# Input transposed tile by tile with its norm, and weights loaded one stage earlier

### Which function is being tuned?

```python
def reference(x, c, ctx, c_ctx, w_mod, b_mod, norm1_g, w_in, ...):
    s_lat, s_ctx = silu(c), silu(c_ctx)
    h_ctx = ctx
    for layer in range(DEPTH):                       # DEPTH = 2
        need_ctx_out = layer < DEPTH - 1
        mod_l = split((s_lat @ w_mod[layer] + b_mod[layer])[:, None, :], 6)
        mod_c = split(s_ctx @ w_mod[layer] + b_mod[layer], 6)
        ul = modulate(rms_norm(x, norm1_g[layer]), mod_l[0], mod_l[1]) @ w_in[layer]
        uc = modulate(rms_norm(h_ctx, norm1_g[layer]), mod_c[0], mod_c[1]) @ w_in[layer]
        y_l, y_c = token_mixers(ul, uc, ...)         # mLSTM, SSD, windowed attention, concatenated
        x = x + mod_l[2] * (y_l @ w_out[layer])
        x = x + mod_l[5] * (square(relu(modulate(rms_norm(x, norm2_g[layer]), mod_l[3], mod_l[4])
                                        @ w_up[layer])) @ w_down[layer])
        if need_ctx_out:
            ...                                      # the same for h_ctx, with mod_c
    return x
```

### Which lines change?

- Layer 0's modulation: groups 0 to 3 are computed after the second token tile is transposed; groups 4 to 11 between the key projections of mLSTM. Input blocks have five buffers, and each tile is normed once it is transposed; the meetings "mod" and "x" are gone.
- The gate weights and the first mLSTM weights (wg, mw) are loaded ahead of the gates stage, for layer 1 at the end of layer 0's feed-forward; wbc, wxs and wzs of SSD in the mLSTM stage; the key and value columns of attention in the SSD stage, into wbc. Attention computes keys and values of all tiles first, then the queries.
- The feed-forward weights take columns of yT's first eight rows, token columns that the output projection has read, and slabs 0 and 1 are loaded while it runs; wd is laid out in two halves.
- The wait for the residual's stores moves from the meeting "norm1" into the gates stage; two memsets move from GpSimd to VectorE.

```diff
...

-    RW.cur = 0
-    bm = RW.take("bm", [128, 48], F32)
-    g12 = RW.take("g12", [128, 16], F32)
-    wm = [RW.take(f"wm{i}", [128, 8, 512], BF16) for i in range(2)]
-    RW.cur = 0
-    xin = [RW.take(f"xin{i}", [128, D], F32) for i in range(3)]
+    bm = RC.take("bm", [128, 48], F32)
+    g12 = RC.take("g12", [128, 16], F32)
+    wg = RC.take("wg", [128, 8, 32], BF16)
+    wbc = RC.take("wbc", [128, 8, 256], BF16)
+    wm = [RY.place(f"wm{i}", [128, 8, 512], BF16, i * 8192) for i in range(2)]
+    xin = [RY.place(f"xin{i}", [128, D], F32, 16384 + i * 4096) for i in range(5)]
...
-    wbc = RW.take("wbc", [128, 8, 256], BF16)
...
-    wa = RW.take("wa", [128, 8, 768], BF16)
+    wa = RW.take("wa", [128, 8, 512], BF16)
...
-    wu = [RY.take(f"wu{i}", [128, 8, 512], BF16) for i in range(2)]
-    wd = [RY.take(f"wd{i}", [128, 4, 1024], BF16) for i in range(2)]
-    hid = [RY.take(f"hid{i}", [128, 4, 512], BF16) for i in range(2)]
-    rl = [RY.take(f"rl{i}", [128, 512], F32) for i in range(2)]
+    wu = [yT[:, 0:8, i * 1024:i * 1024 + 512] for i in range(2)]
+    wd = [yT[:, 0:8, i * 1024 + 512:i * 1024 + 1024] for i in range(2)]
+    hid = [RY.place(f"hid{i}", [128, 4, 512], BF16, 8 * NT * 2 + i * 4096) for i in range(2)]
+    rl = [RY.place(f"rl{i}", [128, 512], F32, 8 * NT * 2 + 8192 + i * 2048) for i in range(2)]
...
+    def pe_mod0(pe, fg, b):
+        pe.wait_ge(*at(f"ld_wm0{fg % 2}", fg))
+        if fg >= 2:
+            pe.wait_ge(*at("mod_add", 0, fg - 2))
+        pe_mod(pe, 0, fg, wm[fg % 2], ps[b + fg % 2])
...
             mm.then_inc(*sig("m_K", l, u))
+            if l == 0 and u >= 3 and u % 2 == 1:
+                pe_mod0(pe, 4 + (u - 3) // 2, 4)
...
     def a_units(l):
...
-        return [(ti, f) for ti in range(5) for f in (range(5) if ti > 0 or l < DEPTH - 1 else range(1))]
+        return [(ti, 0) for ti in range(5)] + [(ti, f) for ti in out_tiles(l) for f in range(1, 5)]
...
-            if u + 1 == len(units) or units[u + 1][0] != ti:
+            if f == 0:
...
-            pe.wait_ge(*at(f"ld_wd{sl % 2}", l, sl))
+            pe.wait_ge(*at(f"ld_wd{sl % 2}", l, sl, 1))
...
-            mm = pe.matmul(ps[4 + i % 3][:, 0:n], lhsT=wd[sl % 2][:, fc, c * 128:(c + 1) * 128], rhs=hid[s % 2][:, fc, 0:n], start=fc == 0, stop=fc == 3)
+            mm = pe.matmul(ps[4 + i % 3][:, 0:n], lhsT=wd[sl % 2][:, 4 * (c // 4) + fc, (c % 4) * 128:(c % 4 + 1) * 128], rhs=hid[s % 2][:, fc, 0:n], start=fc == 0, stop=fc == 3)
...
-        for fg in range(12):
-            pe.wait_ge(*at(f"ld_wm0{fg % 2}", fg))
-            if fg >= 4:
-                pe.wait_ge(*at("mod_add", 0, fg - 4))
-            pe_mod(pe, 0, fg, wm[fg % 2], ps[fg % 4])
-        meet(pe, "pe", "mod")
-        for tb in range(NB):
-            pe.wait_ge(*at(f"ld_x{tb % 3}", tb))
-            for hf in range(2):
-                i = 2 * tb + hf
-                if i >= 4:
-                    pe.wait_ge(*at(f"x_cp{hf}", tb - 2))
-                for j in range(4):
-                    k = hf * 4 + j
-                    tr = pe.transpose(out=ps[i % 4][:, j * 128:(j + 1) * 128], in_=xin[tb % 3][:, k * 128:(k + 1) * 128], identity=ident_f)
-                tr.then_inc(*sig("x_tr", tb, hf))
-        meet(pe, "pe", "x")
+        for i, (s0, n, _) in enumerate(TILES):
+            for tb in range(s0 // 128, (s0 + n) // 128):
+                pe.wait_ge(*at(f"ld_x{tb % 5}", tb))
+                for hf in range(2):
+                    q = 2 * tb + hf
+                    if q >= 4:
+                        pe.wait_ge(*at(f"x_cp{hf}", tb - 2))
+                    for j in range(4):
+                        k = hf * 4 + j
+                        tr = pe.transpose(out=ps[q % 4][:, j * 128:(j + 1) * 128], in_=xin[tb % 5][:, k * 128:(k + 1) * 128], identity=ident_f)
+                    tr.then_inc(*sig("x_tr", tb, hf))
+            if i == 1:
+                for fg in range(4):
+                    pe_mod0(pe, fg, 6)
+            if i >= 1:
+                if i >= 3:
+                    pe.wait_ge(*at("n_ln", 0, 1, i - 3))
+                pe_n_sum(pe, 0, 1, i - 1, ps[4 + (i - 1) % 2])
+        pe.wait_ge(*at("n_ln", 0, 1, 2))
+        pe_n_sum(pe, 0, 1, 4, ps[4])
         for l in range(DEPTH):
-            if l == 0:
-                pe_norm(pe, l, 1)
...
+        dve.wait_ge(*at("st_xs", l, 4))
...
+        if l == 0:
+            for fg in range(4, 12):
+                dve_mod_add(dve, 0, fg, ps[4 + fg % 2], bm)
+            dve_mod_end(dve, 0, g12, 1)
...
+        for g in range(2):
+            dve.memset(BTz[g][:], 0.0).then_inc(*sig("s_zb", l, g))
...
+            if ti == 1:
+                dve.wait_ge(*at("s_z0", l))
...
-        for fg in range(12):
-            dve_mod_add(dve, 0, fg, ps[fg % 4], bm)
-        dve_mod_end(dve, 0, g12)
-        meet(dve, "dve", "mod")
-        for tb in range(NB):
-            dve.tensor_copy(out=xT[:, 0:4, tb * 128:(tb + 1) * 128], in_=ps[(2 * tb) % 4][:, :].rearrange("p (a t) -> p a t", a=4))._wait_ge(*at("x_tr", tb, 0)).then_inc(*sig("x_cp0", tb))
-        meet(dve, "dve", "x")
+        for i, (s0, n, _) in enumerate(TILES):
+            for tb in range(s0 // 128, (s0 + n) // 128):
+                dve.tensor_copy(out=xT[:, 0:4, tb * 128:(tb + 1) * 128], in_=ps[(2 * tb) % 4][:, :].rearrange("p (a t) -> p a t", a=4))._wait_ge(*at("x_tr", tb, 0)).then_inc(*sig("x_cp0", tb))
+            if i == 1:
+                for fg in range(4):
+                    dve_mod_add(dve, 0, fg, ps[6 + fg % 2], bm)
+                dve_mod_end(dve, 0, g12, 0)
+                dve.wait_ge(*at("mod_g", 0, 0))
+            if i >= 1:
+                dve_n_tile(dve, 0, 1, i - 1)
+        dve_n_tile(dve, 0, 1, 4)
...
-        meet(act, "act", "mod")
-        for tb in range(NB):
-            act.copy(out=xT[:, 4:8, tb * 128:(tb + 1) * 128], in_=ps[(2 * tb + 1) % 4][:, :].rearrange("p (a t) -> p a t", a=4))._wait_ge(*at("x_tr", tb, 1)).then_inc(*sig("x_cp1", tb))
-        meet(act, "act", "x")
+        for i, (s0, n, _) in enumerate(TILES):
+            for tb in range(s0 // 128, (s0 + n) // 128):
+                act.copy(out=xT[:, 4:8, tb * 128:(tb + 1) * 128], in_=ps[(2 * tb + 1) % 4][:, :].rearrange("p (a t) -> p a t", a=4))._wait_ge(*at("x_tr", tb, 1)).then_inc(*sig("x_cp1", tb))
+            act_n_sq(act, 0, 1, i)
+            if i >= 1:
+                act_n_rs(act, 0, 1, i - 1, ps[4 + (i - 1) % 2])
+                act_n_h(act, 0, 1, i - 1)
+        act_n_rs(act, 0, 1, 4, ps[4])
+        act_n_h(act, 0, 1, 4)
...
+    def pool_wm0(pool, fg):
+        if fg >= 2:
+            pool.wait_ge(*at("mod_mm", 0, fg - 2))
+        pool.dma_start(out=wm[fg % 2][:], in_=wmod_v[0][:, :, fg * 512:(fg + 1) * 512]).then_inc(*dma(f"ld_wm0{fg % 2}", fg))
+
+    def pool_mw(pool, l):
+        pool.dma_start(out=wg[:, :, 0:16], in_=win_v[l][:, :, OFF_MLI:OFF_MLI + 16]).then_inc(*dma("ld_wg", l, 0))
+        pool.dma_start(out=wg[:, :, 16:32], in_=win_v[l][:, :, OFF_DT:OFF_DT + 16]).then_inc(*dma("ld_wg", l, 1))
+        pool.dma_start(out=mw[0][:], in_=win_v[l][:, :, 512:1024]).then_inc(*dma("ld_mw0", l, 0))
+        pool.dma_start(out=mw[1][:], in_=win_v[l][:, :, 1024:1536]).then_inc(*dma("ld_mw1", l, 0))
...
     def pool_att(pool, l):
-        pool.dma_start(out=wa[:, :, 512:768], in_=win_v[l][:, :, OFF_AQ + 512:OFF_AQ + 768]).then_inc(*dma("ld_wak", l))
-        for m in range(4):
-            for g in range(2):
-                a, b = OFF_AQ + g * 256 + m * 64, m * 128 + g * 64
-                pool.dma_start(out=wa[:, :, b:b + 64], in_=win_v[l][:, :, a:a + 64]).then_inc(*dma("ld_wa", l, 2 * m + g))
+        pool_perm(pool, l, wa, OFF_AQ, "ld_wa")
...
-        pool.dma_start(out=mw[0][:], in_=win_v[l][:, :, 512:1024]).then_inc(*dma("ld_mw0", l, 0))
-        pool.dma_start(out=mw[1][:], in_=win_v[l][:, :, 1024:1536]).then_inc(*dma("ld_mw1", l, 0))
...
+        if l == 0:
+            for fg in range(6, 12):
+                pool_wm0(pool, fg)
...
+            if s == 0:
+                pool.dma_start(out=wbc[:], in_=win_v[l][:, :, OFF_XBC + 512:OFF_XBC + 768]).then_inc(*dma("ld_wbc", l))
+            if s >= ns - 2:
+                pool.wait_ge(*at("m_Q", l, ns - 1))
+                pool_perm(pool, l, wxs, OFF_XBC, "ld_wxs", 2 * (s - ns + 2), 2 * (s - ns + 3))
...
+        pool.wait_ge(*at("m_O", l, ns - 1))
+        pool_perm(pool, l, wzs, OFF_Z, "ld_wzs")
...
     def pool_ssd(pool, l):
         rev, off, ends = s_order(l)
-        pool.dma_start(out=wbc[:], in_=win_v[l][:, :, OFF_XBC + 512:OFF_XBC + 768]).then_inc(*dma("ld_wbc", l))
-        for m in range(4):
-            for g in range(2):
-                a, b = OFF_XBC + g * 256 + m * 64, m * 128 + g * 64
-                pool.dma_start(out=wxs[:, :, b:b + 64], in_=win_v[l][:, :, a:a + 64]).then_inc(*dma("ld_wxs", l, m, g))
-        for m in range(4):
-            for g in range(2):
-                a, b = OFF_Z + g * 256 + m * 64, m * 128 + g * 64
```

(101 more changed lines are left out.)

6 lines of the change are left out of this document (removed).

### Where does the old version spend its time?

How to read it: one execution, slowest core, us unless ns; L and a number is a source line. 1 busy time by engine, 2 the same in 40 slices (tenths; PEclk the granted TensorE clock), 3 DMA queues, 4 the chain that set the end, 5 groups by cost and what they waited for, 6 DMA issues and landing times.

```text
span 3143.0 us, 42553 instructions; the slowest of 8 cores (3109.1 to 3143.0 us)
## 1 busy us (share of the span) xinstructions
PE 2389.9 (76%) x14650; PEld 1239.4 (39%) x14650; DVE 1664.1 (53%) x2830; ACT 1281.3 (41%) x2232; POOL 575.2 (18%) x546
## 2 busy tenths in 40 slices
PE   1428665776467889999997487758666778999998
PEld 1316443443231335555543354434333123444444
DVE  0242575555484346566665436646557434666665
ACT  0353565445368442111114436634555754211112
POOL 1001122335380000000000021142547200000000
PEclk9859897888799999999998799979878999999999
DMA  9722001300302315444202310040003222213112
GB/s 144 224 61 40 14 1 11 24 1 1 47 5 37 121 23 84 66 74 79 41 14 81 73 28 1 1 34 1 1 1 48 41 107 36 45 29 50 31 27 108
DMA packets 150332, 145.77 MB, mean 46 GB/s; under 512 B 58668, under 2 KB 120236, under 8 KB 149872
## 3 DMA queue, kind: packets, MB, share of 16 engines
q0 software_dynamic: 124208, 83.56, 19.8%
q1 hardware_dynamic: 25920, 59.49, 5.4%
HBM read 200.37 MB, written 26.21 MB: 72 GB/s over the span
## 4 chain that ended last, share of the span: by engine, by line
PE 56%; DVE 13%; ACT 11%; issue 10%; DMA 6%; POOL 5%; DVEq 1%; POOLq 0%; ACTq 0%; SPq 0%
PE ps L957 15%; PE ps L944 14%; PE ps L926 6%; PE ps L679 5%; DMA W_wm<-w_mod 2%; ACT X_PTa L1734 2%; PE ps L552 2%; PE ps L895 2%; POOL X_C L1805 1%; DVE X_qTa L1346 1%; ACT W_sW L1648 1%; DVE W_ntmp L1071 1%; ACT H_hT L1490 1%; ACT X_mh L1607 1%; ACT H_hT L1477 1%
## 5 line engine op out<-in xcount | busy, mean ns | idle before, releaser
L957 PE MATMUL ps<-Y_hid,Y_wd 128*128 128x512 bf16 (+1 forms) x2304 | 494.8, 371 | 24.2 <-DVE X_xT L1434 24.2
L944 PE MATMUL ps<-H_hT,Y_wu 128*128 128x512 bf16 (+1 forms) x2304 | 486.6, 370 | 23.0 <-DMA Y_wu<-w_up 23.0
L1761 ACT ACTIVATE Y_rl<-ps 128x512 f32<-128x512 f32 (+1 forms) x288 | 164.6, 573 | 738.0 <-PE ps L944 726.0
L1434 DVE SCALAR_TENSOR_TENSOR X_xT<-ps,C_modp,X_xT 128x512 f32<-128x512 f32 (+1 forms) x576 | 405.2, 719 | 70.7 <-PE ps L957 34.2
L1417 DVE TENSOR_TENSOR Y_hid<-Y_rl 128x512 bf16<-128x512 f32 (+1 forms) x288 | 190.3, 663 | 338.6 <-ACT Y_rl L1761 338.1
L944 PEld LDWEIGHTS ps<-H_hT,Y_wu 128*128 128x128 bf16 x2304 | 227.1, 99 | 271.1 <-issue 26.7
L957 PEld LDWEIGHTS ps<-Y_hid,Y_wd 128*128 128x128 bf16 x2304 | 225.4, 99 | 269.4 <-issue 34.8
L926 PE MATMUL ps<-Y_yT,W_wo 128*128 128x512 bf16 (+1 forms) x864 | 181.9, 373 | 9.7 <-DVEq L396 9.7
L1734 ACT ACTIVATE X_PTa<-ps 128x1024 bf16<-128x1024 f32 x160 | 156.6, 1018 | 45.1 <-PE ps L886 25.8
L1951 POOL DMA_DIRECT2D Y_wu<-w_up x16 | 14.2, 888 | 727.5 <-PE ps L926 421.5
L895 PE MATMUL ps<-X_PTa,X_va 128*128 128x512 bf16 x320 | 98.0, 388 | 49.8 <-ACT X_PTa L1734 37.5
(11 more groups left out here) (261 smaller groups left out, 4382.8 us busy)
## 6 DMA issues: line engine op xcount, KB each, us to landing
W_wm<-w_mod POOLq DMA_DIRECT2D x24, 1024.0 KB, 11.3
xs_scratch<-X_xT SPq DMA_DIRECT2D x8, 2048.0 KB, 8.9
X_xT<-xs_scratch SPq DMA_DIRECT2D x8, 2048.0 KB, 18.7
Y_wu<-w_up POOLq DMA_DIRECT2D x16, 1024.0 KB, 11.8
Y_wd<-w_down POOLq DMA_DIRECT2D x16, 1024.0 KB, 10.7
W_xin<-x SPq DMA_DIRECT2D x16, 512.0 KB, 4.9
W_mw<-w_in POOLq DMA_DIRECT2D x8, 1024.0 KB, 9.2
out<-W_xo SPq DMA_DIRECT2D x16, 512.0 KB, 2.7
```

Source lines behind the costliest of these rows:

```text
L944: mm = pe.matmul(ps[fc][:, 0:n], lhsT=wu[sl % 2][:, k, fc * 128:(fc + 1) * 128], rhs=hT[:, k, s0:s0 + n], start=k == 0, stop=k == 7)
L957: mm = pe.matmul(ps[4 + i % 3][:, 0:n], lhsT=wd[sl % 2][:, fc, c * 128:(c + 1) * 128], rhs=hid[s % 2][:, fc, 0:n], start=fc == 0, stop=fc ...
L1434: dve.scalar_tensor_tensor(out=xT[:, c, s0:s0 + n], in0=ps[4 + i % 3][:, 0:n], scalar=modp[l][:, 40 + c, j:j + 1], in1=xT[:, c, s0:s0 + n] ...
L1761: act.activation(out=rl[fc % 2][:, 0:n], in_=ps[fc][:, 0:n], func=AF.Relu)._wait_ge(*at("f_up", l, s, fc)).then_inc(*sig("f_rl", l, s, fc))
```

### How fast was the old version?

| | before |
|---|---|
| time, median of 3 runs (lowest, highest) | 3286.0 us (3155.08, 3441.42) |
| profiled execution: its own time | 3144.57 us |
| its span on the slowest core | 3143.0 us |
| spans of the 8 cores | 3109.1 to 3143.0 us |
| PE (TensorE matmul) busy | 2389.9 us, 76% |
| DVE (VectorE) busy | 1664.1 us, 53% |
| ACT (ScalarE) busy | 1281.3 us, 41% |
| POOL (GpSimd) busy | 575.2 us, 18% |
| mean granted TensorE clock of the cores | 0.902 to 0.910 |
| DMA busy in the first two of 40 slices of the span | 0.9, 0.7 |

### Did it help?

Change in run time: -4.3%.

| | before | changed |
|---|---|---|
| runs with both dies undisturbed, us | 3134.75, 3155.08 | 3006.37, 3008.85, 3009.38 |
| ratio of the times | | 0.9565, 95% interval 0.9491 to 0.964 |
| profiled execution: time, span, us | 3144.57, 3143.0 | 3006.37, 3004.7 |
| PE, DVE, ACT, POOL busy, us | 2389.9, 1664.1, 1281.3, 575.2 | 2378.5, 1669.2, 1278.7, 574.6 |

Some executions of any of these kernels have one die at a lower granted clock and take longer; the median of 3286.0 us in the table of before holds such ones, and they are left out of every comparison from here on. The change takes 4.35% off, 138.3 us from span to span. The work is the same on every engine to within 12 us: what went is waiting.

The account below looks back on a forecast made before the run. The prediction took the kernel, where the change acts, to be bound by transfers standing behind a meeting. Its terms, 80 + 10 + 14 - 15 + 25 + 35 + 20 = 169 us off 3144.57, gave near 2980; it forecast 2985 us, range 2935 to 3065.

Parts of the forecast that it names:

- The front, 80 us for norm 1: Layer 0's front: eight modulation groups leave, 60 us of transfers, transposing overlaps the norm, and norm 1 ends 80 us earlier.
- Gate and key weights are there in time, another 10 us: Layer 0's gates and key projection: weights loaded in time save 10 us of the 32.4 us put to GpSimd's late arrival.
- late to a meeting: Later stages: GpSimd's strided load issues can delay its arrival, so SSD, attention and feed-forward count 25, 35 and 20 us saved.
- 32.4 us for GpSimd's late arrival: Gates of both layers: waiting laid to GpSimd arriving late, of which 10 us in layer 0 and 14 us in layer 1 would go.
- 15 us given back in the key projection: Layer 0's key projection: six groups at 7 us each pass through two buffers, so it grows from 33.19 to about 48 us.
- SSD 25 us: SSD: of 20.5 and 15.0 us of waiting for its weights, 25 us are saved.
- Attention 35 us: Attention: of 39.4 us of waiting for its weights, 35 us are saved.
- Feed-forward 20 us: Feed-forward: of 23.0 us of waiting for its first slabs, 20 us are saved.
- Layer 1's front 14 us: Layer 1's gates and key projection: weights there in time save 14 us of the 32.4 us put to GpSimd's late arrival.
- The prediction's case against itself: Front bound by transfers, norm 1 only 30 us earlier, key projection stalling 40 us, meetings held up: about 3130 us; within 2%, chance 0.06.

### Why was the prediction right in direction and too high in the sum?

The main cause of the measured 4.35% is that transfers which stood behind meetings now run beside the work of the stage before. With the weights of SSD, attention and the feed-forward issued at their old places, and all else changed, the kernel took 3085.32 and 3092.66 us against 3008.85: that is 80 of the 132 us (3140.78 less 3008.85). The rest comes from layer 0's front: with all twelve modulation groups put back there the kernel took 3029.93 us, so the deferral of eight is worth 21 us, and what is left of the change there (x loaded beside the modulation, each tile normed behind its transposing, gate and key weights loaded early) brings the value projection 34.0 us forward.

The forecast of 2985 us took 160 us off the profiled 3144.57, and its terms added up to 169; 138.2 came off in the profiled executions. The direction and the main mechanism, transfers behind meetings, were right. Two steps failed. One is that the gates start at once when their weights are there: it left out that GpSimd's loads in flight hold the meeting, which cost 13.6 us ahead of the gates. The other is that attention and layer 1's front get back nearly all of PE's idle time there: 35 and 14 us were counted, and 21.8 and 5.9 came. The terms in turn:

- **The front, 80 us for norm 1: 77.7, with luck.** The term was made of 60 us of transfers that leave and 20 us of overlap. The four groups that stay were to take about 30 us but were done at 53.9, since x and the early weights came in beside them, so the modulation ended only 39.7 us sooner than 93.64. From there to the end of norm 1 it took 63.3 us instead of 101.3, which is 38.0. The two misses nearly cancel. In the second part ScalarE set the pace, as forecast: 48.27 us of work in 64.30, in turn with VectorE.
- **"Gate and key weights are there in time, another 10 us": failed.** They were there, and the gates stage, which before had also waited for the first key weights, took 32.8 us instead of 40.3. But the gates did not start. GpSimd had issued the loads of modulation groups 4 and 5 at 97 us, ahead of its arrival at the meeting, and arrived only when they were down, at 129.7 us: all engines stood still from 117.2 to 130.8, 13.6 us where it had been 5.7. The 90 us of the two terms became 77.3. With those loads issued behind the meeting the first gate product came at 118.9 us; with SyncE's load moved behind it, at 128.2. The prediction had named the danger, late to a meeting, for the strided loads of the later weights alone; the front's sum holds nothing for it. Its figure of 32.4 us for GpSimd's late arrival was a misreading too: that is all of PE's idle time before the gates of both layers, most of it the norm of the last tile.
- **15 us given back in the key projection: 21.5.** The pace of about 7 us a group was right: the six issues came at 172.16 to 206.23 us, 6.8 us apart on average. What the term left out is the ends: the first buffer comes free 8.6 us into the projection, and the last load takes 11.7 us to land. Seen from PE, 11.2 us of the 55.6 are idle, against 0.8 of 34.1 before, the eight groups' own products take some 6, and the projection's products are slower behind a wait:

```profile
175.74 3.65 PE L549 MATMUL ps<-H_hT,W_mw 128*128 128x256 bf16 x32
184.79 5.68 PE L549 MATMUL ps<-H_hT,W_mw 128*128 128x256 bf16 x32
```

  The granted clock was 1.00 (2.4 GHz) in the first and averaged 0.62 over the second, between the two levels of 1.2 and 2.4 GHz, which follows 4.55 us of waiting for a group. Three such pieces cost 5.4 us in all.
- **SSD 25 us: 31.2.** The two fronts gained more than the wait for two weights less the late meeting. With those weights late again 20.7 us were lost; for the other 10.5 us no run isolates a cause. In the kernel before, VectorE waited 10.5 us in each layer for a memset of GpSimd, and this wait is gone with the two memsets moved to VectorE; the prediction had no term for it.
- **Attention 35 us: failed, 21.8 (14.2 in layer 0 and 7.6 in layer 1).** This is the largest single miss, with the front's. PE's wait of 39.4 us for the weights was counted as nearly all saved, but the stage's pace is GpSimd's. Its rotary products in layer 0, in the changed kernel:

```profile
L1832 POOL TENSOR_TENSOR X_at<-X_aq,X_tab 128x512 f32<-128x512 f32 x20 | 32.6, 1630 | 7.4 <-ACT X_aq L1724 6.4 <-DMA X_tab<-rope 1.0
L1834 POOL TENSOR_TENSOR X_at<-X_at,X_at 128x512 f32<-128x512 f32 x20 | 30.6, 1531 | 4.8 <-DVE X_at L1373 2.5
```

  Forty instructions, 63.2 us, stand between the stage's start and its first score, and from 792.75 us to their end they run back to back without a wait for another engine. Before, they began 30.3 us after GpSimd's first issue of the stage (870.50 less 840.18) and now 8.0 us after it (772.56 less 764.55), but they end only 16 us sooner counted from there, since the queue now waits 6.4 us for ScalarE's first units.
- **Feed-forward 20 us: right, 21.1**, and 24.4 with the end of layer 1.
- **Layer 1's front 14 us: failed, 5.9.** The 13.8 us that the profile puts down to GpSimd are PE's whole idle time ahead of the gates, and the prediction counted them whole. Most of it passed while the last tile was normed: before the change the norm ended at 1754.8 us, GpSimd issued the gate weights at 1755.89 and the gates began at 1760.1, so only some 5 us were there to be had. In the changed kernel PE still stands 9.3 us; the norm ends at 1648.4 us and the gates begin at 1649.2.

The prediction's case against itself was that the front stays bound by transfers, so that norm 1 ends only 30 us sooner. The DMA share was indeed 1.04 from the start to the end of norm 1, but only the four groups waited for it, up to 53.9 us. Behind them no engine waited for a transfer, and PE's transposing waited for VectorE's copies (19.7 us).

### What carries over to other kernels?

A load moved ahead of a meeting is a gain only if its engine's arrival does not wait for it. Here GpSimd's drain, its first step at a meeting, held the meeting until its loads in flight had landed: issue such loads early enough to land before the drain, or behind it. Price a removed wait by the next limit of that stage, read from the busiest engine in the stretch, and not by the wait's own length, which also counts time in which the engine had nothing to do. Here a chain of loads through two buffers cost its pace times their number plus the time to the first free buffer and the last landing.

### What did the runs show of the hardware?

GpSimd's drain at a meeting ended only when its loads had landed, though its issue records ended long before. In the changed kernel the two issues of 1 MB ended at 98.7 us; the loads took 22.9 and 31.9 us to land, the second at 129.7, and though the norm had ended at 117.2 the engines went on only at 130.6. With those loads moved behind the meeting, the last norm operation ended at 118.1 us and the gates began at 118.9. SyncE did not behave so: in that kernel its load, issued at 118.17 us just ahead of the same meeting and 5.3 us in flight, held nothing up. The profile names SyncE for this wait in the changed kernel (28.2 us, L439) and GpSimd in the kernel in which SyncE's load alone was moved behind the meeting (24.54 us at the same line), though GpSimd's loads landed about 1 us before the end of the meeting in both: at a meeting the name of the releaser is the weakest part of the row. The Trainium skill, page "Perfetto Trace Analysis", section "DMA Instruction — SWDGE (GPSIMD)", says that the recorded end of such a DMA is the end of writing its descriptors and not of the data's movement. The trace agrees: 0.87 us recorded for an issue and 22.9 us to landing.

From the start to 117.2 us the DMA share was 1.04 in the changed kernel, at 202 and 251 GB/s, against 141 GB/s at a share of 1.03 in the kernel before, when w_mod alone was moved. So a full share is not one figure of GB/s. Part of this is the counting: the profile gives 1024 KB for a w_mod load, which is its size in bf16, while 2 MB of float32 are read for it; x and its store stay float32. How much more is due to the cast or to the queue was not tried.

TensorE's granted clock was 0.50, the lower level of 1.2 GHz, throughout the idle window from 117.2 to 130.8 us, and averaged 0.63 in the gates behind it. In the key projection it averaged 0.88 with the groups between its units, where PE waited 11.2 us for them, and 1.00 with all groups in front.
